# A hybrid decoder trunk on eight cores: fillers around the first mixes, one projection piece moved, and a later start for GpSimd's token combinations

## The diff under test

The scale row's tile grows to 128 partitions and is cleared by VectorE; row 0 is loaded after tile 1 instead of before it, and the spread multiplies all 128 rows of it by ones. The fillers ahead of the spread go from 11 to 9; five are added ahead of the mix of tile 0 and three ahead of the mix of tile 1. VectorE scales the tile's own table before that of the tile before it, and TensorE waits for each apart. One `begin` piece is moved ahead of tile 7's turn. GpSimd's first `combine_tokens` waits for `h_done` of all eight tiles. At the end the sum of the two half sums of squares is folded into two activations of ScalarE. Declarations of tiles and semaphores are left out below; `tables_scaled(t)` is `t + 1 + max(0, min(t, EDGE_FIRST) - 1)`, with `EDGE_FIRST` 3.

```diff
@@ -733,8 +737,9 @@
 
             load_tile(0)
             sp.dma_start(mix_m[:, 0:FIRST_TABLES], pool_tables[:, 0:FIRST_TABLES]).then_inc(table_in[0], 16)
-            sp.dma_start(scale_row[:, :], first_row(pool_scale)).then_inc(rows_in[0], 16)
             load_tile(1)
+            sp.wait_ge(rows_cleared, 1)
+            sp.dma_start(scale_rows[0:1, :], first_row(pool_scale)).then_inc(rows_in[0], 16)
             sp.dma_start(small[:, :], small_tables).then_inc(small_in, 16)
             for g in range(G):
                 load_map(g)
@@ -851,6 +856,8 @@
                 first_hi, first_lo = f32(a_cols(a_hi, t - TH)), f32(a_cols(a_lo, t - TH))
                 pool.wait_ge(t_part, t - TH + 1)
                 pool.wait_ge(a_done, t + 1)
+                if t == TH:
+                    pool.wait_ge(h_done, TT)
                 chain.mark(tt(of[T3], of[T3], f32(a_cols(a_lo, t))[:, low, :], ALU.subtract))
                 chain.mark(tt(of[T1], of[T1], first_lo[:, low, :], ALU.subtract))
                 chain.wait(1)
@@ -869,7 +876,7 @@
                     add(t, t, x_p[:, t, :], y_stp[:, t % 4, :])
                     pool.wait_ge(x1_done, t + (t < ADDED_BY_DVE))
                 pool.dma_start(x_scr[t], x_p[:, t, :]).then_inc(x_stored[t // TH], 16)
-            pool.wait_ge(mix_scaled, TH)
+            pool.wait_ge(mix_scaled, tables_scaled(TH - 1))
             pool.wait_ge(edge_mixed, 1)
             pool.wait_ge(pw_scaled, G)
             for t in range(TH, TT):
@@ -1112,7 +1119,7 @@
                 last.then_inc(tr_done, 1)
 
 
-            FIRST_IDLE, X2_IDLE = 11, 4
+            FIRST_IDLE, MIX_IDLE, X2_IDLE = 9, (5, 6), 4
 
             def mix_edges():
 
@@ -1126,7 +1133,7 @@
                 last.then_inc(edge_mixed, 1)
 
             def pool_mix(t):
-                pe.wait_ge(mix_scaled, t + 1)
+                pe.wait_ge(mix_scaled, tables_scaled(t))
                 halved = t == HALVED_TILES
                 if t >= 2:
                     pe.wait_ge(d_split, split_parts(0 if t == 2 else t - 1) - halved)
@@ -1139,6 +1146,7 @@
                     last = mm(dst[:, c, :], x_p[:, t, c * P:(c + 1) * P], mix[:, t % 4, g * P:(g + 1) * P],
                               start=(c % (KT // 2) == 0), stop=(t == 0 and c % (KT // 2) == KT // 2 - 1))
                 if 0 < t < EDGE_FIRST:
+                    pe.wait_ge(mix_scaled, tables_scaled(t) + 1)
                     for c in range(KT):
                         g = c // GC
                         last = mm(dst[:, c, 0:WMAX], x_p[:, t - 1, c * P:(c + 1) * P],
@@ -1180,14 +1188,16 @@
             def spread(row, bank):
 
                 for n in range(2):
-                    last = mm(ps[:, bank + n, :], ones[0:1, :], row[:, n * HALF:(n + 1) * HALF], start=True, stop=True)
+                    last = mm(ps[:, bank + n, :], ones[:, :], row[:, n * HALF:(n + 1) * HALF], start=True, stop=True)
                 last.then_inc(rows_spread, 1)
 
             pe.wait_ge(eps_done, 1)
             keep_busy(FIRST_IDLE, 5)
             pe.wait_ge(rows_in[0], 16)
-            spread(scale_row, SCALE_BANK)
+            spread(scale_rows, SCALE_BANK)
+            keep_busy(MIX_IDLE[0], 5)
             pool_mix(0)
+            keep_busy(MIX_IDLE[1], 3)
             pool_mix(1)
             for half in range(2):
                 for t in range(FIRST_PROJECTED):
@@ -1207,6 +1217,7 @@
                     begin(0, 0, 1, 0)
                 if m == TT + 2:
                     begin(0, 0, 1, 1)
+                    begin(0, 0, 0, 2)
                 t = m - 3
                 if 0 <= t < TT:
                     if t == TH + 1:
@@ -1216,9 +1227,9 @@
                     elif t >= 1:
                         pe.wait_ge(a_done, t)
                     transposes(t, y_stp[:, t % 4, :], first_turn_bank(t))
-            for q in (2, 3):
-                for r in range(2):
-                    begin(0, 0, r, q)
+            begin(0, 0, 1, 2)
+            for r in range(2):
+                begin(0, 0, r, 3)
 
 
             pe.wait_ge(yn_done, TT)
@@ -1935,8 +1946,11 @@
                 act.wait_ge(half_ended, n + 1)
                 run(sq_last[:, n * HALF:(n + 1) * HALF], ps[:, 6 + n, :], ACT.Square,
                     accum_out=stat[:, 0, n:n + 1]).then_inc(last_squared, 1)
-            act.wait_ge(last_summed, 1)
-            run(stat[:, 0, 2:3], stat[:, 0, 2:3], ACT.Sqrt, scale=1.0 / d, bias=stat[:, 0, 7:8]).then_inc(last_root, 1)
+                act.wait_ge(last_squared, n + 1)
+                if n == 0:
+                    chain.mark(run(stat[:, 0, 4:5], stat[:, 0, 0:1], ACT.Identity, scale=1.0 / d, bias=stat[:, 0, 7:8]))
+            chain.wait()
+            run(stat[:, 0, 2:3], stat[:, 0, 1:2], ACT.Sqrt, scale=1.0 / d, bias=stat[:, 0, 4:5]).then_inc(last_root, 1)
             act.wait_ge(out_ready, 2)
             act.dma_start(out[:, last_part(1)], y_tok[:, last_part(1)]).then_inc(out_done, 16)
 
@@ -2032,6 +2046,7 @@
 
             dve.memset(ones[:, :], 1.0)
             dve.memset(stat[:, 0, 7:8], EPS).then_inc(eps_done, 1)
+            dve.memset(scale_rows[:, :], 0.0).then_inc(rows_cleared, 1)
             def square_half(t):
                 dve.wait_ge(tile_in[t], 16)
                 right = x_p[:, t, HALF:]
@@ -2054,12 +2069,13 @@
                     dve.wait_ge(band_done, 1)
                     dve.tensor_scalar(mix[:, 0, :], band[:, :], scale, None, ALU.mult).then_inc(mix_scaled, 1)
                     return
-                if t < EDGE_FIRST:
-                    dve.tensor_scalar(before_mix[:, t - 1, :], before_m, stat[:, t - 1, 2:3], None, ALU.mult)
                 groups, table = (a.rearrange("p (g n) -> p g n", g=G) for a in (mix[:, t % 4, :], band[:, :]))
                 dve.tensor_scalar(groups[:, :, 0:WMAX], first_of[t].rearrange("p (g n) -> p g n", g=G),
                                   scale, None, ALU.mult)
                 dve.tensor_scalar(groups[:, :, WMAX:], table[:, :, WMAX:], scale, None, ALU.mult).then_inc(mix_scaled, 1)
+                if t < EDGE_FIRST:
+                    dve.tensor_scalar(before_mix[:, t - 1, :], before_m, stat[:, t - 1, 2:3], None,
+                                      ALU.mult).then_inc(mix_scaled, 1)
 
             def pool_low(t):
                 if t < HALVED_TILES:
@@ -2591,8 +2607,6 @@
             for n in range(2):
                 part = slice(n * HALF, (n + 1) * HALF)
                 dve.wait_ge(last_squared, n + 1)
-                if n == 1:
-                    tt(stat[:, 0, 2:3], stat[:, 0, 0:1], stat[:, 0, 1:2], ALU.add).then_inc(last_summed, 1)
                 chain.mark(tt(y_tok[:, part], ps[:, 6 + n, :], gain_last[:, part], ALU.mult))
             dve.wait_ge(last_root, 1)
             dve.wait_ge(x2_kept, 1)
```

More of the change, by code:

```diff
@@ L332, in hybrid_trunk @@
         pw_lo = place("pw_lo", [P, KT, GW], F32R, "G", 18 * TILE)
-        scale_row = place("scale_row", [1, d], F32, "G", 21 * TILE)
+        scale_rows = place("scale_rows", [P, d], F32, "G", 21 * TILE)
         conv = [place("conv0", [P, 2, SEQ], F32, "T"), place("conv1", [P, 2, SEQ], F32, "G", 17 * TILE)]
@@ L464, in hybrid_trunk @@
             "edge_in edge_root edge_scaled edge_mixed edge_done")
-        small_in, gain_pre_in = sems("small_in gain_pre_in")
+        small_in, gain_pre_in, rows_cleared = sems("small_in gain_pre_in rows_cleared")
         gain_in, eps_done, cols_in, rows_spread = sems("gain_in eps_done cols_in rows_spread")
@@ L495, in hybrid_trunk @@
         last_root, out_ready, out_done = sems("last_root out_ready out_done")
-        half_ended, last_squared, last_summed = sems("half_ended last_squared last_summed")
+        half_ended, last_squared = sems("half_ended last_squared")
         act_chain, dve_chain, pool_chain = sems("act_chain dve_chain pool_chain")
@@ L521, in hybrid_trunk, with tables_scaled @@
         HALVED_ROOTS = 2
+        def tables_scaled(t):
+            return t + 1 + max(0, min(t, EDGE_FIRST) - 1)
         def half_root(t):
```

## What the kernel has to compute

```python
def pool_mixer(h, w_groups, scale):      # layer 0: trailing means over 2/4/8/16 tokens, less the token
    ...
        parts.append((c - c_shift) / count - hf[..., lo:hi])
    diff = jnp.concatenate(parts, axis=-1).reshape(b, s, POOL_GROUPS, POOL_GROUP_DIM)
    y = jnp.einsum('bsgc,gcd->bsgd', diff, w_groups.astype(jnp.float32)).reshape(b, s, d)
    return (y * scale.astype(jnp.float32)).astype(h.dtype)
...
    for layer in range(DEPTH):           # 2 layers, d = 1024, 1024 tokens, float32
        h = rms_norm(x, gains[0])
        m = pool_mixer(...) if layer % 2 == 0 else retention(...)
        x = x + rms_norm(m, gains[1])
        h = rms_norm(x, gains[2])
        f = conv_glu(h, mlp_w_up[layer], mlp_conv_w[layer], mlp_conv_b[layer], mlp_w_down[layer])
        x = x + rms_norm(f, gains[3])
```

## The kernel as it stood

| | before |
|---|---|
| time, median of 3 runs | 1086.24 us (1085.73 to 1107.34) |
| the profiled execution's own time | 1087.27 us |
| its span, slowest core (of all cores) | 1085.5 us (1080.1 to 1085.5) |
| TensorE busy | 1075.6 us, 99% of the span |
| VectorE, ScalarE, GpSimd busy | 769.4, 473.8, 317.4 us |
| granted TensorE clock, 6 to 8 us | 1.00 |
| granted TensorE clock, 8 to 12 us | 0.64 |
| granted TensorE clock, 12 to 22.6 us | 0.50 |
| granted TensorE clock, 22.6 to 26 us, and after | 0.97, then 1.00 |
| TensorE busy, 26 to 40, 40 to 60, 60 to 80 us | 12.89, 19.94, 19.32 us |
| chain that ended last | PE 93%, DVE 4%, ACT 2%, DMA 1% |

### Profiler output for the unedited kernel

The page is one execution under the profiler, slowest core; times in us unless marked ns, Lnnn a source line. Parts: engine busy times, 40 slices in busy tenths (PEclk is TensorE's granted clock), DMA queues, the critical chain, the costliest instruction groups (busy, mean ns, idle before and its releaser), DMA issues.

```text
span 1085.5 us, 15760 instructions; the slowest of 8 cores (1080.1 to 1085.5 us)
## 1 busy us (share of the span) xinstructions
PE 1075.6 (99%) x6222; PEld 947.8 (87%) x6222; DVE 769.4 (71%) x996; ACT 473.8 (44%) x719; POOL 317.4 (29%) x343
## 2 busy tenths in 40 slices
PE   9999999999999999999999999999999999999997
PEld 8998888888888888888888888898889999999996
DVE  4799999888898898878956868983453402435366
ACT  4864454434344443435543347661216211124365
POOL 3459357466374454110010004110004100301120
PEclk7999999999999999999999999999999999999999
DMA  8431356555544646438858875853238625999892
GB/s 250 175 117 40 108 140 155 141 149 142 131 136 120 175 99 154 128 79 251 242 167 257 245 230 180 261 203 114 94 112 265 214 78 179 333 332 321 288 290 81
DMA packets 69163, 194.74 MB, mean 179 GB/s; under 512 B 8129, under 2 KB 10001, under 8 KB 69090
## 3 DMA queue, kind: packets, MB, share of 16 engines
q1 hardware_dynamic: 50386, 138.51, 40.3%
q0 software_dynamic: 18560, 55.09, 18.8%
q10 hardware_dynamic: 144, 0.13, 0.0%
HBM read 160.68 MB, written 40.89 MB: 186 GB/s over the span
## 4 chain that ended last, share of the span: by engine, by line
PE 93%; DVE 4%; ACT 2%; DMA 1%; issue 0%; SPq 0%; DVEq 0%; ACTq 0%
PE ps L1073 24%; PE ps L1074 24%; PE ps L1075 24%; PE ps L1369 16%; PE ps L1411 1%; DVE ring_lo L2002 1%; PE ps L1139 1%; PE ps L1111 1%; DMA x_p<-in_x 1%; ACT junk L1593 1%; PE ps L1144 0%; DVE y_stp L2018 0%; PE ps L1514 0%; DVE y_st L2018 0%; DVE y_st L2013 0%
## 5 line engine op out<-in xcount | busy, mean ns | idle before, releaser
L1073 PE MATMUL ps<-a_hi,w_hi 128*128 128x512 f32 (+1 forms) x416 | 149.6, 360 | 0.1
L1075 PE MATMUL ps<-a_hi,w_lo 128*128 128x512 f32 (+1 forms) x416 | 148.3, 356 | 0.0
L1074 PE MATMUL ps<-a_lo,w_hi 128*128 128x512 f32 (+1 forms) x416 | 148.2, 356 | 0.0
L1073 PE MATMUL ps<-ring_hi 128*128 128x512 f32 x308 | 120.2, 390 | 0.2 <-DVE ring_lo L2002 0.2
L1074 PE MATMUL ps<-ring_lo,ring_hi 128*128 128x512 f32 x308 | 119.8, 389 | 0.0
L1075 PE MATMUL ps<-ring_hi,ring_lo 128*128 128x512 f32 x308 | 119.8, 389 | 0.0
L2144 DVE SCALAR_TENSOR_TENSOR conv<-u_t,cols,conv 128x1023 f32<-128x1023 f32 x80 | 107.2, 1340 | 17.8 <-ACT conv L1686 16.2
L1073 PE MATMUL ps<-t_hi,sum_hi 128*128 128x512 f32 x240 | 93.4, 389 | 0.0
L1074 PE MATMUL ps<-t_lo,sum_hi 128*128 128x512 f32 x240 | 93.4, 389 | 0.0
L1075 PE MATMUL ps<-t_hi,sum_lo 128*128 128x512 f32 x240 | 93.4, 389 | 0.0
L1073 PEld LDWEIGHTS ps<-a_hi,w_hi 128*128 128x128 f32 x416 | 78.6, 189 | 11.5 <-issue 0.3
(11 more groups left out here) (343 smaller groups left out, 2564.9 us busy)
## 6 DMA issues: line engine op xcount, KB each, us to landing
w_raw<-in_weights SPq DMA_DIRECT2D x94, 512.0 KB, 4.8
raw_more<-in_weights SPq DMA_DIRECT2D x48, 512.0 KB, 8.8
w_own<-in_weights SPq DMA_DIRECT2D x32, 512.0 KB, 7.9
sum_scratch<-conv POOLq DMA_DIRECT2D x52, 256.0 KB, 5.0
w_raw<-in_weights SPq DMA_DIRECT2D x44, 256.0 KB, 4.2
w_raw<-sum_scratch SPq DMA_DIRECT2D x42, 256.0 KB, 4.0
w_raw<-g_scratch SPq DMA_DIRECT2D x32, 256.0 KB, 3.4
g_scratch<-conv POOLq DMA_DIRECT2D x11, 512.0 KB, 5.5
```

The source lines that it names most:

```text
L1073: mm(dst, lhs[0], rhs[0], start=start, stop=False, skip_group_check=more)
L1074: mm(dst, lhs[0], rhs[1], start=False, stop=False, skip_group_check=more)
L1075: return mm(dst, lhs[1], rhs[0], start=False, stop=stop, skip_group_check=more)
```

## Expected

TensorE, busy 99% of the span, was taken to bound the kernel. From 1086.2 us, the start added 0, the late combinations net of the turn 2.1, the end took 0.1: 1088.2 us, range 1083.5 to 1092.5.

## Timing with the edit

Slower: a run takes 0.78% more time than it did.

The change made the kernel slower: 1094.55 us (median of 4 executions, 1092.49 to 1096.39) against 1086.24 us before, a ratio of 1.0078 with a 95% interval of 1.0065 to 1.0092.

The account below looks back on a forecast made before the run.

Parts of the forecast that it names:

- The wait for the late combinations: GpSimd's combinations start 4.3 us later; beyond the slack 2.9 us becomes a TensorE wait, net about +2.1 us with the turn.
- 1.4 us of slack: Last quarter of the first split ready at 116.2 us, TensorE at that product by 117.6 us.
- The gain at the turn: At tile 7's turn, the begin piece put ahead fills TensorE's 0.79 us wait.
- The faster scaling of tile 7: Last scaled tile, ready just before 80.1 us, comes perhaps 1 us earlier with VectorE undisturbed.
- The start: Spread, fillers, mixes and first projections: 2.9 + 2.5 - 3 - 2.3, about 0; up to 4 us gained or lost.
- a later spread and fillers, 5.4 us: Ahead of the mixes: spread 2.9 us later, at about 8.8 us, and 2.5 us in the sum for new fillers.
- 5.3 us that a faster clock should give back: Earlier 2.4 GHz: mix 1 takes 4 us in place of 7, projections up to 22.6 us take 2.3 us less.
- eight new fillers: At the start: 16 records, 3.5 us at 0.22 us each at the low clock.
- The end: At the kernel's end, a gain of 0.1 us.

## Looking back

### Why the prediction was wrong

**The main cause of the loss of 8 us is GpSimd's wait for the eight scaled tiles.** Without it the changed kernel took 1089.42 us in place of 1094.55 us, and put alone into the kernel before it made that slower by 0.35% (0.20 to 0.51%). It is the largest single part and not the whole: of the 7.8 us that the median core lost, 3.6 us arose at the start. The prediction, 1088.2 us in a range of 1083.5 to 1092.5 us, had its direction and the mechanism of the wait and was too small: two terms of its sum were mis-sized, the cost of the wait (2.1 us said with the turn, 4.2 us measured) and that of the start (about 0 said, 3.6 us measured on the median core).

**The wait for the late combinations (predicted 2.9 us less 0.8 us won at the turn, measured 4.2 us together).** Here t_lo is the low part of the combined tiles, a_lo and w_lo those of activations and weights; VectorE makes all of them for TensorE. The prediction took the combinations to start 4.3 us later, set 1.4 us of slack against it, and stopped at TensorE's first wait for t_lo. The start was late as said: against a changed kernel without the wait, 4.4 us on core 4, counted from the first edge mix, the first product of `mix_edges`, some 27 us in (49.7 against 45.3 us). The visible wait was even smaller than said, 2.0 to 2.1 us on every core. What failed is the step that the wait is the whole cost. VectorE splits all four combined tiles in a row, ahead of its other work, so all of that was late too; from the first edge mix to a product at 218 us TensorE took 193.1 us with GpSimd's wait and 189.7 us without, 3.4 us less, and in the kernel before the wait alone took it from 188.9 to 192.9 us. A half clock behind the wait is not what makes the difference. With eight filler products put into TensorE's wait the clock fell on no core, and only 0.4 us came back (192.7 us), since TensorE now waited 0.8 us for VectorE's next split (w_lo); and in the kernel with the scale row early the same wait of 2.0 to 2.1 us left the clock up on seven cores of eight, which then waited 0.7 us for w_lo, and the stretch took 192.8 us. The rule on this clock in the Trainium skill, page "TensorE: Matmul & The Clock Gate", section "What's actually happening", is that the low rate is the default and activity releases it; the traces agree with it in part: behind a wait of 2.0 to 2.1 us the half rate came on seven of eight cores in one kernel and on one of eight in another, and on none with the wait filled.

**The gain at the turn (predicted 0.8 us, measured a loss).** The piece ahead of tile 7's turn did fill the wait of 0.8 us for the scaled tile. But tile 7 was ready at 76.4 us and turned at 79.48 us, behind the whole piece. Its outcome goes through ScalarE and VectorE, which idled 2.89 us for it, and TensorE then waited 0.7 us for a_lo and 0.7 us for w_lo. With GpSimd's wait already out, putting the piece back gave 0.8 us (189.7 to 188.9 us). The prediction named the wait that goes and not those that come.

**The faster scaling of tile 7 (predicted 1 us for VectorE, right).** It took 1.28 us in place of 2.3 us on all eight cores, and 2.3 us again when GpSimd's wait was taken out; but with the piece ahead of it the turn was not waiting for it any more. The Trainium skill, page "SBUF — State Buffer", section "Who interferes with whom", says that a VectorE instruction with two inputs in SBUF contends with a GpSimd instruction that reads SBUF; the trace agrees, for this scaling reads two such inputs and had GpSimd's combinations beside it only where it took 2.3 us.

**The start (predicted about 0, measured 3.6 us on the median core, 2.0 us from latest core to latest core).** The prediction set a later spread and fillers, 5.4 us, against 5.3 us that a faster clock should give back in tile 1's mix and the projections. On core 0, from whose rows it was worked out, it came out: the first edge mix moved from 29.5 to 30.0 us, and both mixes ran at the high clock there and on every other core, as the prediction hoped. The step that failed is to take core 0 for the kernel. Core 0 had 13.7 us of half clock before the change in the profiled execution. Of the other seven one had 6.8 us by the granted clock in the first 23 us, two had 3.4 us and four none (of these, core 5 was at the half rate until about 13.5 us by the length of its products, although the clock's column reads 1.00), so they had less to win, three of them nothing, and paid the same. The prediction also counted eight new fillers, three of them ahead of tile 1's mix. There are eleven, five and six (the 3 in the call is the bank that they write), and on core 4 their 22 records took 2.8 us at the high clock; the prediction's 3.5 us for 16 at the low clock stands as 2.5 us in its sum, so this term came near by luck. The row was some 1.7 us less late than said on core 4 (7.11 us, not 8.8 us) and as late as said on two others (8.86 and 9.00 us). The spread behind the wait for it took 3.0 to 3.8 us on six cores, where before one core of eight had more than 2.2 us; but it took 3.8 us also on three cores of eight where the row was early and nothing waited, so the wait is not its only reason.

With the row loaded early and spread from one row, edge mixes began 2.1 us earlier in the median. In the time of the slowest core the row's share is not settled: taking the lateness out of the changed kernel gave 0.26% (1.0078 to 1.0052), taking it out where GpSimd's wait and the moved piece were undone already gave 0.02% (1.0028 to 1.0026), with overlapping intervals in both. The spans of the median core, averaged over the executions, fell by 2.2 us and by 0.8 us.

**The end (predicted 0.1 us).** From the end of TensorE's last product to that of the last instruction on an engine every core took 3.1 us (3.09 to 3.10) in place of 3.2 us (3.16 to 3.17), which agrees.

**The sum.** By ratios to before, taking one part back after another: 1.0078 with all, 1.0034 without GpSimd's wait, 1.0028 with the piece back, 1.0026 with the row early, each to about 0.0013. The median core's span, averaged over each kernel's executions, goes 1089.6, 1086.0, 1084.7, 1083.9 us, and was 1081.8 and 1082.0 us before; single executions lie up to 1.3 us off these. So GpSimd's wait makes 3.6 us of 7.8 us there, the piece 1.3 us, the row 0.8 us and the rest 1.9 us. This rest lies ahead of the first edge mix (26.9 against 25.0 us in the median), so it belongs to the fillers and the order of the first tables, which weren't taken apart. One lead is the filler count ahead of the spread: with eleven and an early row, one core of sixteen in two kernels took over 3 us for the spread; with nine and an early row, five of sixteen did. It wasn't tried alone. Open also is why cores 4 and 5 lost 5.5 to 7.6 us in the down projection (waits for ring_lo) in the profiled execution of the changed kernel: no experiment showed more than 1.3 us there, GpSimd's wait in or out, and the changed kernel's own four executions had core 4 at 1094.4, 1092.6, 1085.6 and 1088.7 us, so it is not in each of them. It may be what taking GpSimd's wait out gave beyond 3.4 us, which was 5.1 us in all.

### What to carry to other kernels

A helper engine off the critical path still has a deadline; before making it wait, take the time of its last outcome, its users' queue order and the first consumer, and count what stands behind that consumer's wait as well, because the engine in between passes the delay on to its other work (here VectorE, busy without a gap behind its first late split). A piece of filler work put ahead of a turn can cost more than the wait that it fills: here it was 2.9 us of work against a wait of 0.8 us, and what exceeded the wait delayed the chain behind the turn. And for a gain from the clock look at all cores: the slowest core's half clock may be that execution's chance and not the kernel's.

### What the runs showed of the hardware

- The granted clock's column reads 1.00 in the first microseconds although the products run at half rate: on core 4 after the change nine fillers took 4.21 us for 18 records (0.23 us each), five later ones 1.28 us for 10 (0.13 us each), with 1.00 in the column over both. On core 5 of before the column reads 1.00 up to 18 us, over products that took 3.78 us where others took 2.0 us. At the start the length of a known product tells the clock, not the column.
- Waits of 2.0 to 2.1 us of TensorE, behind 24 us in which it was busy without a gap, were followed by a stretch at half clock on seven cores of eight in the changed kernel, and on one of eight in the kernel with the scale row early. With eight products of ones in that wait the clock read 1.00 on all eight. So a wait of this length can bring the half clock and needn't.
- In the four kernels that spread the scale row from all 128 rows, the mix of tile 0 behind it ran at the high clock on all 32 cores (1.95 to 2.07 us). In the four that spread it from one row it took over 2.4 us on 19 of 32 cores, although two of them had the five fillers in between. The row was also loaded later in all of the first four, so the two are not separated.
- The 4 KB row, issued behind tile 1's 512 KB, came before that tile on core 4 (spread at 7.11 us, VectorE's first work on tile 1 at 8.49 us) and released the spread at 9.00 us on core 7: between 6.87 and 9.00 us over the cores. Issued ahead of tile 1, it made the spread wait on one core of eight before the change, by 0.25 us.
